# Each feed-forward in two passes over its weights, with the sample's attention steps spread over the second and third pass

### What is the reference?

```python
D_MODEL, SEQ, DEPTH, DEC_BATCH, DEC_SEQ, PAST_LEN, PAGE_SIZE = 1024, 2048, 2, 128, 8, 2048, 128
TOK_WIDTH = MEM_WIDTH = 512; FOX_HEADS, FOX_HEAD_DIM, MEM_HEADS, N_MEM, D_FF = 8, 64, 4, 256, 2816

def swiglu(x, w_gu, w_down):
    g, u = jnp.split(x @ w_gu, 2, axis=-1)
    return (jax.nn.silu(g) * u) @ w_down
...
def shared_kv(h, g_kv, w_kv, g_fox_k, w_fg, b_fg):
    B, S, _ = h.shape
    hn = rmsnorm(h, g_kv)
    k, v = jnp.split(hn @ w_kv, 2, axis=-1)
    k = rmsnorm(k.reshape(B, S, FOX_HEADS, FOX_HEAD_DIM), g_fox_k)
    v = v.reshape(B, S, FOX_HEADS, FOX_HEAD_DIM)
    logf = jax.nn.log_sigmoid((hn @ w_fg + b_fg).astype(jnp.float32))
    return k, v, logf
...
    for l in range(DEPTH):                      # decoder, for the prompt and for the sample
        z = rmsnorm(h, g_mix[l]) @ w_in[l]
        z_tok, z_mem = z[..., :TOK_WIDTH], z[..., TOK_WIDTH:]
        if l < N_A:
            tok, st = pool_mix(pool_prev[l], z_tok, w_pool[l], pool_scale[l])
        else:
            q = rmsnorm(z_tok.reshape(B, S, FOX_HEADS, FOX_HEAD_DIM), g_fox_q[l - N_A])
            tok = fox_attention(q, k_all, v_all, f_q, f_all, q_pos, k_pos).reshape(B, S, TOK_WIDTH)
        qm = rmsnorm(z_mem.reshape(B, S, MEM_HEADS, MEM_HEAD_DIM), g_mem_q[l])
        mo = mem_attention(qm, mem_k[l], mem_v[l]).reshape(B, S, MEM_WIDTH)
        h = h + jnp.concatenate([tok, mo], axis=-1) @ w_out[l]
        h = h + swiglu(rmsnorm(h, g_ffn[l]), w_gu[l], w_down[l])
        if l == N_A - 1:
            k_new, v_new, logf_new = shared_kv(h, g_kv, w_kv, g_fox_k, w_fg, b_fg)
```

### What does the change do?

Each feed-forward runs in two passes, and each pass reads all of its weights: the first passes over tiles 4 and 0, the second over 1, 2, 3; in layer 1 the third over 0, 1, 2 and the fourth over 3, 4. The sample's rows are thus through the first feed-forward after the first pass. Its projections for the shared keys and the queries, with weights loaded in halves into areas of their own, come between the first units of the second pass. 43 calls of slot() follow in the second pass, 16 in the shared keys, 40 in the attention, and 47 in the third pass, behind which the sample's output projection comes. The pass over the sample's last feed-forward is the fourth. Two instead of three weight buffers serve the second and the third pass. The finished rows of tiles 0 to 2 are transposed and written during the fourth pass. The programs of the other engines get the same calls in the same places.

```diff
-FT = ((4, 0, 1, 2, 3), (0, 1, 2, 4, 3))
+PASSES = ((0, (4, 0)), (0, (1, 2, 3)), (1, (0, 1, 2)), (1, (3, 4)))
+AT = ({4: 0, 0: 1}, {1: 1, 2: 2, 3: 3}, {0: 1, 1: 2, 2: 3}, {3: 1, 4: 0})
+NBLK = 11
+GUB = {}
+GUN = {}
+GUP = {}
+for p_ in range(4):
+    for blk_ in range(NBLK):
+        GUB[(p_, blk_)] = blk_ % (3 if p_ in (0, 3) else 2)
+for s_ in range(3):
+    of_ = [k_ for k_ in GUB if GUB[k_] == s_]
+    for n_, k_ in enumerate(of_):
+        GUN[k_] = n_ + 1
+        GUP[k_] = of_[n_ - 1] if n_ else None
+SLOTS = (range(0), range(9, 52), range(0, 47), range(0))
...
-    wgu = [sb("wgu%d" % i, [128, 8, 2, 256], BF16, a) for i in range(3)]
-    wdn = [sb("wdn%d" % i, [128, 4, D], BF16, a) for i in range(2)]
-    aT = [sb("aT%d" % i, [128, 4, n], BF16, a) for i, (_, n) in enumerate(TILES)]
+    wgu_a = [sb("wgu%d0" % i, [128, 8, 2, 256], BF16, a) for i in range(2)]
+    wdn_a = [sb("wdn%d0" % i, [128, 4, D], BF16, a) for i in range(2)]
+    aT = [sb("aT%d" % i, [128, 4, 512 if i else 128], BF16, a) for i in range(4)]
     sg = [sb("sg%d" % i, [128, 512], F32, a) for i in range(2)]
+    ktok_s = sb("ktok_s", [128, 512], F32, a)
+    kb16_s = sb("kb16_s", [128, 512], BF16, a)
+    ktmp_s = sb("ktmp_s", [128, 512], F32, [place["mvb0"]])
+    a = [R0]
+    wdn_b = [sb("wdn%d1" % i, [128, 4, D], BF16, a) for i in range(2)]
+    wgu_b = [sb("wgu%d1" % i, [128, 8, 2, 256], BF16, a) for i in range(2)]
+    wgu2 = sb("wgu2", [128, 8, 2, 256], BF16, [place["aT2"]])
+    WGU = (wgu_a + [wgu2], wgu_b + [wgu2])
+    WDN = (wdn_a, wdn_b)
...
+    wS = [sb("wS0", [128, 8, 512], BF16, [place["xn0"]]), sb("wS1", [128, 8, 512], BF16, [place["Vr1"]]),
+          sb("wS2", [128, 8, 512], BF16, [place["xn3"]])]
...
             for c in range(8):
-                if l and i < 4 and c in (3, 5, 7):
-                    slot()
...
+        def sample_queries(half):
+            w.wait_ge(T.sem("ws%d" % half), 32)
+            for c in range(half * 4, half * 4 + 4):
+                key = ("ip", 1, 4, c)
+                bk = B.take(ALL, key)
+                w.wait_ge(*B.empty(key))
+                for kk in range(8):
+                    w.wait_ge(*T.at("xn", (("mix", 1, 4), kk)))
+                    mm = e.matmul(bk[:, 0:128], lhsT=wS[half][:, kk, (c % 4) * 128:(c % 4 + 1) * 128], rhs=Xs[:, kk, :],
+                                  start=kk == 0, stop=kk == 7)
+                mm.then_inc(*B.full(key))
+                if c % 4:
+                    head_norm_sum(1, 4, c - 1)
+            head_norm_sum(1, 4, half * 4 + 3)
...
-        def ffn(l, ahead, hook):
-            blk = 0
+        def ffn(p, hook):
+            l, tiles = PASSES[p]
+            banks = ALL if p in (1, 2) else WIDE
+            blk = u = 0
             for gi, (j0, nj) in enumerate(GROUPS):
                 for jb in range(nj // 2):
-                    s = blk % 3
-                    w.wait_ge(T.sem("wgu%d" % s), 32 * (((4, 4, 3)[s] if l else 0) + blk // 3 + 1))
-                    for k, i in enumerate(FT[l]):
+                    s = GUB[(p, blk)]
+                    for i in tiles:
+                        hook(u)
+                        u += 1
                         n = TILES[i][1]
-                        if blk == 0 and k + ahead < NT:
-                            norm(("ffn", l, FT[l][k + ahead]))
+                        w.wait_ge(T.sem("wgu%d" % s), 32 * GUN[(p, blk)])
                         for jj in range(2):
                             for half in range(2):
                                 key = ("gu", l, j0 + 2 * jb + jj, i, half)
-                                bk = B.take(WIDE, key)
+                                bk = B.take(banks, key)
                                 w.wait_ge(*B.empty(key))
                                 for kk in range(8):
                                     w.wait_ge(*T.at("xn", (("ffn", l, i), kk)))
-                                    mm = e.matmul(bk[:, 0:n], lhsT=wgu[s][:, kk, half, jj * 128:(jj + 1) * 128],
+                                    mm = e.matmul(bk[:, 0:n], lhsT=WGU[l][s][:, kk, half, jj * 128:(jj + 1) * 128],
                                                   rhs=xn[i][:, kk, :], start=kk == 0, stop=kk == 7)
                                 mm.then_inc(*B.full(key))
                     blk += 1
-                wd = wdn[gi % 2]
-                w.wait_ge(T.sem("wdn%d" % (gi % 2)), 16 * (l * 3 + gi // 2 + 1))
-                for k, i in enumerate(FT[l]):
+                wd = WDN[l][gi % 2]
+                for i in tiles:
+                    hook(u)
+                    u += 1
                     n = TILES[i][1]
-                    if gi == 5:
-                        hook(k)
+                    w.wait_ge(T.sem("wdn%d" % (gi % 2)), 16 * (p * 3 + gi // 2 + 1))
                     for c in range(8):
                         key = ("dn", l, gi, i, c)
-                        bk = B.take(WIDE, key)
+                        bk = B.take(banks, key)
                         w.wait_ge(*B.empty(key))
                         for jj in range(nj):
                             w.wait_ge(*B.drained(("gu", l, j0 + jj, i, 1)))
-                            mm = e.matmul(bk[:, 0:n], lhsT=wd[:, jj, c * 128:(c + 1) * 128], rhs=aT[i][:, jj, :],
+                            mm = e.matmul(bk[:, 0:n], lhsT=wd[:, jj, c * 128:(c + 1) * 128], rhs=aT[AT[p][i]][:, jj, :],
                                           start=jj == 0, stop=jj == nj - 1)
                         mm.then_inc(*B.full(key))
-            hook(NT)
+            hook(u)
...
-        project(4, 0)
-        w.wait_ge(T.sem("w1in"), 32)
-        norm(("mix", 1, 4))
-        in_proj(1, 4, w1in)
+        def next_norms(u):
+            if u in (2, 4, 6):
+                norm(("ffn", 0, u // 2))
+
+        def sample_chain(u):
+            if u == 1:
+                norm(("kv", 4))
+            elif u == 2:
+                project(4, 0)
+            elif u == 3:
+                norm(("mix", 1, 4))
+                keys(4, 0)
+            elif u in (5, 7):
+                sample_queries((u - 5) // 2)
+            if u in SLOTS[1]:
+                slot()
+
+        ffn(0, next_norms)
+        ffn(1, sample_chain)
...
             if t == 0:
                 norm(("kv", i))
-                slot()
             project(i, t)
-            if t:
-                slot()
-            keys(*KVCH[q - 1])
+            if q > 1:
+                keys(*KVCH[q - 1])
             slot()
         keys(*KVCH[-1])
...
         for J in range(4):
             norm(("mix", 1, J))
-            slot()
...
-                if k % 4 == 3:
+                if k % 8 == 7:
                     slot()
...
             if J == 3:
-                slot()
-                slot()
-                out_proj(1, 4)
                 norm(("ffn", 1, 0))
             out_proj(1, J)
 
-        def outputs(k):
-            if k == 0:
-                return
-            i = FT[1][k - 1]
-            for t in range(TILES[i][1] // 128):
+        def outputs(chunks):
+            for i, t in chunks:
...
+        def sample_end(u):
+            if u < 2:
+                norm(("ffn", 1, u + 1))
+            if u in SLOTS[2]:
+                slot()
+            if u in (48, 49):
+                out_proj(1, 4, range((u - 48) * 4, (u - 48) * 4 + 4))
+            elif u in (50, 51):
+                norm(("ffn", 1, u - 47))
+
+        def finish_rows(u):
+            if 2 <= u < 14:
+                outputs(OUTS[u - 2:u - 1])
+            elif u == 33:
+                outputs(OUTS[12:16])
+            elif u == 34:
+                outputs(OUTS[16:])
+
+        ffn(2, sample_end)
+        ffn(3, finish_rows)
...
-        def gu_weights(l, blk):
-            s = blk % 3
-            if blk >= 3:
-                w.wait_ge(*B.filled(("gu", l, 2 * blk - 5, FT[l][-1], 1)))
+        def gu_weights(p, blk):
+            l = PASSES[p][0]
+            s = GUB[(p, blk)]
+            before = GUP[(p, blk)]
+            if before is not None:
+                w.wait_ge(*B.filled(("gu", PASSES[before[0]][0], 2 * before[1] + 1, PASSES[before[0]][1][-1], 1)))
             for half in range(2):
                 c0 = half * DFF + blk * 256
-                e.dma_start(out=wgu[s][:, :, half, :],
+                e.dma_start(out=WGU[l][s][:, :, half, :],
                             in_=w_gu[l][:, c0:c0 + 256].rearrange("(k p) n -> p k n", p=128)).then_inc(T.sem("wgu%d" % s), 16)
 
-        def ffn_weights(l):
-            blk = 0
+        def dn_weights(p, gi):
+            l = PASSES[p][0]
+            j0, nj = GROUPS[gi]
+            if gi >= 2:
+                w.wait_ge(*B.filled(("dn", l, gi - 2, PASSES[p][1][-1], 7)))
+            elif p in (1, 3):
+                w.wait_ge(*B.filled(("dn", l, gi + 4, PASSES[p - 1][1][-1], 7)))
+            e.dma_start(out=WDN[l][gi % 2][:, 0:nj, :],
```

(142 more changed lines are left out.)

231 lines of the change are left out of this document (127 added, 104 removed).

### What does the profiler show before the change?

How to read it: one execution, slowest core, us unless ns; L and a number is a source line. 1 busy time by engine, 2 the same in 40 slices (tenths; PEclk the granted TensorE clock), 3 DMA queues, 4 the chain that set the end, 5 groups by cost and what they waited for, 6 DMA issues and landing times.

```text
span 2496.1 us, 43264 instructions; the slowest of 8 cores (2483.7 to 2496.1 us)
## 1 busy us (share of the span) xinstructions
PE 2136.7 (86%) x15272; PEld 1121.6 (45%) x15272; DVE 984.2 (39%) x1970; ACT 748.3 (30%) x1527; POOL 403.3 (16%) x454
## 2 busy tenths in 40 slices
PE   3568889999999976666787978987998899999997
PEld 2323344444444433333353644553665444444444
DVE  2344445424433464444333242223222542443345
ACT  1244435111011032222444434444554511001101
POOL 0022220000000012221231322331332000000000
PEclk8688889999999977676758576568556999999998
DMA  9632324133211245545663644675866313223103
GB/s 208 143 51 43 43 35 60 19 50 51 31 21 26 35 69 96 99 86 90 103 98 45 100 70 69 98 102 65 116 100 92 51 18 51 35 24 45 26 1 144
DMA packets 130345, 168.90 MB, mean 68 GB/s; under 512 B 12140, under 2 KB 73708, under 8 KB 130139
## 3 DMA queue, kind: packets, MB, share of 16 engines
q0 software_dynamic: 115328, 134.39, 38.6%
q1 hardware_dynamic: 14811, 31.74, 3.6%
HBM read 278.90 MB, written 20.51 MB: 120 GB/s over the span
## 4 chain that ended last, share of the span: by engine, by line
PE 74%; ACT 8%; issue 7%; DVE 6%; DMA 3%; POOL 1%; DVEq 0%; ACTq 0%; SPq 0%; another core or an unknown queue 0%; POOLq 0%
PE bank L669 26%; PE bank L685 13%; PE bank L875 5%; PE bank L648 5%; PE bank L601 4%; PE bank L812 4%; PE bank L452 3%; PE bank L896 3%; PE bank L430 2%; PE bank L569 2%; ACT rstd L966 1%; DMA stg<-xp 1%; PE bank L879 1%; ACT sq L987 1%; ACT xn L977 1%
## 5 line engine op out<-in xcount | busy, mean ns | idle before, releaser
L669 PE MATMUL bank<-xn,wgu 128*128 128x512 bf16 (+1 forms) x3520 | 653.2, 347 | 2.8 <-DVE xn L1282 2.5
L669 PEld LDWEIGHTS bank<-xn,wgu 128*128 128x128 bf16 x3520 | 315.5, 98 | 337.3 <-issue 6.5
L1347 DVE TENSOR_TENSOR hT<-bank,hT 128x512 f32<-128x512 f32 (+1 forms) x560 | 326.6, 608 | 105.0 <-PE bank L648 46.7
L1067 ACT ACTIVATE sg<-bank 128x512 f32<-128x512 f32 (+1 forms) x220 | 117.1, 533 | 800.5 <-PE bank L669 797.4
L685 PE MATMUL bank<-aT,wdn 128*128 128x512 bf16 (+1 forms) x1760 | 331.2, 349 | 4.1 <-ACT stg L1269 3.2
L1436 DVE TENSOR_TENSOR aT<-bank,sg 128x512 bf16<-128x512 f32 (+1 forms) x220 | 133.9, 611 | 483.1 <-PE bank L669 481.9
L685 PEld LDWEIGHTS bank<-aT,wdn 128*128 128x128 bf16 x1760 | 157.6, 98 | 174.1 <-issue 12.5
L1800 POOL DMA_INDIRECT Vr<-cv,idx x128 | 122.2, 955 | 596.5 <-PE bank L572 334.6
L1241 ACT ACTIVATE PT<-bank,biasJ 128x512 bf16<-128x512 f32 (+1 forms) x320 | 188.0, 618 | 60.4 <-PE bank L896 19.9
L1378 DVE COPY KTg<-bank 128x1024 bf16<-128x1024 bf16 x144 | 99.1, 688 | 263.6 <-PE bank L601 256.8
L875 PE MATMUL bank<-qT,KTp 64*128 64x512 bf16 (+1 forms) x320 | 171.4, 539 | 0.0
(11 more groups left out here) (235 smaller groups left out, 2190.2 us busy)
## 6 DMA issues: line engine op xcount, KB each, us to landing
wgu<-w_gu POOLq DMA_DIRECT2D x44, 512.0 KB, 10.5
wdn<-w_down POOLq DMA_DIRECT2D x10, 1024.0 KB, 15.9
stg<-xp SPq DMA_DIRECT2D x16, 512.0 KB
y_p<-stg SPq DMA_DIRECT2D x16, 512.0 KB
wmkv<-w_mkv POOLq DMA_DIRECT2D x4, 1024.0 KB, 35.2
mks<-cmk POOLq DMA_DIRECT2D x16, 256.0 KB, 5.3
mvs<-cmv POOLq DMA_DIRECT2D x16, 256.0 KB, 4.1
vrp<-stg SPq DMA_DIRECT2D x16, 256.0 KB
```

The costliest lines, as they stand in the source:

```text
L669: mm = e.matmul(bk[:, 0:n], lhsT=wgu[s][:, kk, half, jj * 128:(jj + 1) * 128], rhs=xn[i][:, kk, :], start=kk == 0, stop=kk == 7)
L1347: e.tensor_tensor(out=hT[i][:, c, :], in0=B.t(key)[:, 0:n], in1=hT[i][:, c, :], op=ALU.add).then_inc(*B.drain(key))
```

### How long did it take before?

| | us |
|---|---|
| time, median of 3 runs | 2509.62 (2499.11 to 2510.42) |
| profiled execution, span of the slowest core | 2496.1 |
| TensorE matmul busy | 2136.7 (86%) |
| VectorE busy | 984.2 (39%) |
| ScalarE busy | 748.3 (30%) |
| GpSimd busy | 403.3 (16%) |
| software DMA queue | 134.39 MB, 38.6% of 16 engines |
| HBM read | 278.90 MB |

### Faster or slower?

Change in run time: -3.6%.

The changed kernel takes 2414.09 us (median of 4 runs, 2412.0 to 2417.3) against 2504.36 us for the kernel before (median of 4 runs, 2496.68 to 2510.42): ratio 0.964, 95% interval 0.9606 to 0.9674. It is faster by about 90 us. The profiled execution spans 2410.5 us.

The account below looks back on a forecast made before the run. TensorE was taken to bound the kernel everywhere, at full clock in the feed-forwards and 0.64 to 0.71 between them. The terms summed as 2510 - 153 - 75 + 145 + 35 - 20 = 2442; forecast 2445 us, likely 2375 to 2515.

Parts of the forecast that it names:

- the stretch between the feed-forwards shrinks by 153 us in the attention and 75 us in the shared keys: Between the feed-forwards: about 73 steps leave the attention (-153 us); 17 fewer and the sample's projection moved from shared keys (-75).
- gave 15 us back for waits that the steps had filled: In the attention: 15 us of the 168 us saved is lost to norms and heads whose waits the steps had filled.
- those 66.6 us: Kernel before: TensorE's waiting ahead of the steps' values, 66.6 us over some 134 steps, taken as 0.5 us a step.
- paced by the chain over ScalarE and VectorE: Shared keys: this chain sets the pace, so 17 steps fewer and the sample's projection moved away bring some 75 us.
- a step in a pass costs 1.6 us, so 90 cost 145: Second and third pass: a step's own chain hides behind the next unit; 1.6 us each at the better clock, 145 for 90.
- late weights add 35 us to the passes over 640 columns: First and last pass: one pass's 17.3 MB need 125 us beside about 145 us of matmuls; 35 us added for both.
- the prediction put 84%: Passes with steps: they need about 84% of the DMA engines and should hold.
- earlier output shortens the end by 20 us: End of the kernel: outputs written during the last pass shorten its 76 us by 20.
- The strongest counter-case, a clock of 0.9 in the passes: Passes: small matmuls and late weights lower the clock from 1.00, adding over 100 us, ending near 2550; chance of slower 0.16.

### Why was the prediction right, and where it was not?

It forecast 2445 us, 65 us faster, in a range of 2375 to 2515; the change took the kernel from 2504.36 to 2414.09 us. Direction and mechanism held. The costs of the steps in the passes and of late weights were put too high, the gain at the end too high as well, and one cost was left out.

**The main cause: 90 of the sample's 144 attention steps cost TensorE less inside the feed-forward passes than between them, because it is granted the full clock there.** With the two passes kept and the steps alone put back between the feed-forwards, the kernel took 2484.29 us, 70 us more than the changed one. With those 90 steps left out (and with them the attention of ten of the 16 sequences), the second and third pass were 53 and 66 us shorter, 1.3 us for a step. With 40 steps left out of the attention, it was 85 us shorter, 2.1 us for each. On core 1 the 2.1 us are 1.84 us of busy time and 0.28 of idle time, the 1.3 us are 1.17 and 0.16. So 0.67 of the 0.8 us between them are busy time, of the same matmuls. In the passes TensorE is granted 0.98 to 0.99 of 2.4 GHz, in the attention 0.67, with stretches at 0.50; eight transposes take 0.62 us in the one and 1.03 us in the other.

That it is the clock, and not the stage, shows in the kernel before, whose attention has the same step at both clocks, 40 us apart. TensorE's timeline on core 1, from the step's first matmuls to the first one behind it, and the granted clock around each (the last figure but two):

```profile
1219.35 0.29 PE L569 MATMUL bank<-Ps,Vr 128*64 128x8 bf16 x8
1219.77 0.62 PE L601 MATMUL bank<-cb,Kr 128*128 128x128 bf16 x8
1220.43 1.89 PE L452 MATMUL bank<-X,w1in 128*128 128x512 bf16 x8
...
1258.35 0.38 PE L569 MATMUL bank<-Ps,Vr 128*64 128x8 bf16 x8
1259.00 1.03 PE L601 MATMUL bank<-cb,Kr 128*128 128x128 bf16 x8
1260.17 0.39 PE L875 MATMUL bank<-qT,KTp 64*128 64x256 bf16 x1
```

```profile
1217.00:1222.00 5.00, 4.62 (x53) 2.41 (x51) 1.69 (x3) 2.94 (x5) 1.12 (x2) 1.00 0.89 132
1258.30:1260.20 1.90, 1.90 (x39) 1.79 (x37) 0.67 (x3) 0.58 (x1) 0.35 (x1) 0.50 0.88 137
```

Between the input projection's matmuls, at 1.00, the step took 1.08 us; between the prompt's scores and values, at 0.50, it took 1.82 us.

The steps' waits matter less than they seem to. In the shared keys, with two steps for each chunk, TensorE stood 56 us for the steps' softmax on ScalarE and VectorE, and with one step there 10 us. But other waits grew meanwhile, and of the 47 us that this took off the stretch only 8 were idle time.

**Step: the stretch between the feed-forwards shrinks by 153 us in the attention and 75 us in the shared keys. Right in size, in part by luck.** On the profiled core the attention, from its first input projection on, went from 749.9 to 598.3 us (-152) and the shared keys from 311.6 to 235.4 (-76). The sum took 2.3 us for a step and gave 15 us back for waits that the steps had filled. The step's busy time of 1.8 us was right. Its wait of 0.5 was an average over both stages: on the profiled core some 42 of those 66.6 us lie in the 24 steps before 1210 us, in the shared keys, and 24 us in the attention, 0.2 for a step. And no waits opened in place of the steps: TensorE's idle time in the attention of core 1 was 101 us with 112 steps, 73 us with 40 and 62 us with none. The two errors cancel, since 153 us for 73 steps is the 2.1 us that was measured. In the shared keys some 37 us came from moving the sample's own projections away (316.1 to 279.4 us on core 1 with the steps where they had been), and 47 us from 16 steps fewer (33 sets of transposes against 17), where the prediction counted 17. That this stretch is paced by the chain over ScalarE and VectorE holds for most of its idle time, 84 us of 201 with no step in it, but did not hide the steps: one still cost 2.0 us there.

**Step: a step in a pass costs 1.6 us, so 90 cost 145. Too high.** They cost 119 us, 1.32 each. That the next unit hides a step's own chain was right: 14 of the 119 us are idle time. The busy time at the low clock was lowered too little for the full one. The 1.08 us of the step at 1219 us of the kernel before could have been read beforehand.

**Step: late weights add 35 us to the passes over 640 columns. Wrong.** The first pass took 158.4 us where 640 of 2176 columns of the old feed-forward's 500.7 us are 147, so 11 us more, and none of its waits is for a weight. Nor is one in the last pass, where TensorE was busy for 159.3 us of the 161.3 to its last down-projection matmul. The DMA engines were as busy as foreseen (18.73 MB at 88.4% in the first pass, where a dense single pass had 24.5%), but every block still landed in time. The first pass's only long wait, 6.0 us, is this one, in the waits of TensorE:

```profile
PE bank L726 <- DVE hT L1448: 6.0, 1, 6.0
```

VectorE does the next tile's normalisation ahead of the additions that free the banks for the down projection, as its timeline shows:

```profile
415.85 4.06 DVE L1385 SCALAR_TENSOR_TENSOR xn<-hT,vecs,rstd 128x512 bf16<-128x512 f32 x6
...
419.83 1.67 DVE L1448 TENSOR_TENSOR hT<-bank,hT 128x128 f32<-128x128 f32 x8
```

So an order of instructions goes with 6 of the 11 us; no run has it changed. Bandwidth was not short in the passes with steps either: a share of 0.68 and 0.70, where the prediction put 84%.

**Step: earlier output shortens the end by 20 us. Too high, and a cost beside it was left out.** With the steps put back the second feed-forward took 529.2 us against 536.4, 7 us less, its second reading of the weights included; no run has the one without the other. The stretch behind the last down-projection matmul went from 12 to 5 us on core 1. The sum had no term for the sample's projections inside the second pass: without any step the pass took 374.8 us against 353 by its share of the columns, 21 us more, 12 of them idle.

**Sum.** The feed-forwards were to grow by 160 us and grew by 143.5 (from 501.9 and 536.4 to 587.0 and 594.8 us on the profiled core). With -228 between them that makes -84, of -86 for the profiled spans, where the forecast's terms made -68. The medians lie 90 us apart; those of the kernel before alone spread over 14 us. That the feed-forwards came so near is in part luck: 26 us too much for the steps and some 24 for late weights stand against the 21 left out and some 13 of the end's gain that did not come.

**The strongest counter-case, a clock of 0.9 in the passes, did not come about.** The second and third pass were granted 0.98 to 0.99 with the steps and 0.98 and 0.99 without them. Small matmuls of 1.2 to 1.4 us between dense ones did not lower it.

### What carries over to other kernels?

Price a piece of work by the place it stands in, not by its own instructions: the same 36 small matmuls cost 1.3 us between dense matmuls at the full clock and 2.1 us between attention blocks at the low one. When the place with the good price lacks the data, a second pass over the weights can be worth it, as long as the DMA engines have room: here 82 MB more from HBM, together with the sample's projections moved in, lengthened the feed-forwards by 25 us (500.7 + 536.4 to 533.3 + 529.2) and shortened the shared keys by 37, and the place it opened for the steps took another 85 us off (2481.4 to 2396.7). Before pricing a wait, read it stage by stage, since an average over two stages is right in neither. A wait that goes away can come back under another name, so compare the idle time of the whole stretch. And where a pass is made short, look at the order of instructions on the helper engines at its start as well as at the bandwidth.

### What did the runs show of the hardware?

**The clock was at 0.50 under a TensorE that never idled.** From 1560 to 1580 us of the kernel without steps in the attention it was busy for 20.00 us and was granted 1.2 GHz; it was the same from 1580 to 1640 us. What ran there were scores over 64 rows and values of 65 columns; the dense 512-column matmuls over 128 rows had 1.00 in the first feed-forward of the kernel before (500 to 860 us). The Trainium skill, page "TensorE: Matmul & The Clock Gate", section "What's actually happening", has the gate follow how busy the array has been recently. By busy time as the profile counts it this stretch should have had the full clock, so here the measurement decides. Which property of these matmuls lowers the clock was not isolated.

**Alternating functions on ScalarE cost table loads, and TensorE hardly waited behind them.** The page after lists, with the mean of one in ns:

```profile
L1113 ACT ACT_TABLE_LOAD x56 | 71.8, 1283 | 174.9 <-DVE tmpS L1503 171.9
...
L1140 ACT ACT_TABLE_LOAD x66 | 84.7, 1283 | 53.6 <-PE bank L710 52.7
```

In the passes ScalarE goes from the gate's Silu (L1140) to the step's Exp (L1113) and back, and the 122 loads take 156.5 us, where the kernel before had 14 loads and 18 us in all; its busy time rose from 748.3 to 907.3 us. The Trainium skill, page "ScalarE: Activation LUTs", section "What ACT_TABLE_LOAD costs", gives about 1283 ns for a load, and the trace agrees. Ahead of the steps' values TensorE waited 4.6 us in the second pass and 5.8 us in the third, all of it put down to VectorE's masking of the last step of a sequence. No run had the steps there without the loads.

**Gathers beside them did not lengthen the transfers of weights.** On core 1 a 512 KB piece of the gate and up weights landed in 8.2 us (median) in the first pass, where no gathers run, in 7.3 us in the second and third, among the gathers, and in 11.0 us in the last, at a DMA share of 0.83 without gathers. In the dense middle of the first feed-forward before it was 8.6 us. The cores differ: on core 5 the first pass had 12.0 us and the last 14.6. What sets these times was not isolated.
